# Shared PSUM bank, one more early projection tile, and another order of the late norm parts in a two-layer encoder step

### Which function is being tuned?

```python
# layer 0: chunked band attention; layer 1: gMLP with a spatial gate
xp = xp + mixer(rms_norm(xp, ln_mix[i]));  xs = xs + mixer(rms_norm(xs, ln_mix[i]))
xp = xp + conv_ffn(rms_norm(xp, ln_ffn[i]), ...);  xs = xs + conv_ffn(rms_norm(xs, ln_ffn[i]), ...)
# the attention mixer ends in   return o @ w_o, k, v
# the gMLP mixer ends in        return (u * mixed) @ w_out
def conv_ffn(h, hist, w_up, conv_w, conv_b, w_down):
    a = h @ w_up
    ...
    return (jax.nn.silu(gate) * val) @ w_down, full[:, -(CONV_W - 1):]
def rms_norm(x, g):
    xf = x.astype(jnp.float32)
    return (xf * lax.rsqrt(jnp.mean(xf * xf, axis=-1, keepdims=True) + EPS) * g).astype(x.dtype)
```

### What does the change do?

In attention's projection the tiles get new places: tiles 0 and 1 share bank 4, tiles 2 and 3 share bank 0, each tile in a half of its own. Only the half at the front starts a bank, and VectorE waits for the second tile of a bank before it adds the first. Six tiles instead of five are begun early; the new one goes between the two heads' turns of the last pair. The sums of squares move to later tiles. In both turns VectorE makes a tile's late low part before the next weight split; for the last tile ScalarE makes the high part before the square, and its table of roots is loaded at the head of the stage (of both down projections too). The last two sums of squares follow the first up unit's high products instead of standing before the last of them. `start` and `stop` mark the first and last matmul of an accumulation.

```diff
@@ -652,8 +652,8 @@
                 if j == len(blocks) - 1:
                     mm.then_inc(pv_done, 1)
 
-    WO_BANKS = (4, 0, 1, 2, 3, 5, 6, 4)
-    WO_EARLY = 5
+    WO_PLACES = ((4, 0), (4, 1), (0, 0), (0, 1), (1, 0), (2, 0), (3, 0), (5, 0))
+    WO_EARLY = 6
     WO_PACE = 2
 
     def wo_pe(pe, d, pairs):
@@ -661,18 +661,18 @@
         n = U_WO + d
         pe.wait_ge(raw_in[raw_slot(n)], 16 * loads_to(n))
         pe.wait_ge(gaps, 1)
-        pe.wait_ge(o_out, pairs[-1] + 1)
+        bank, side = WO_PLACES[d]
         for k in pairs:
-            mm = pe.matmul(psum[:, WO_BANKS[d], :N0], w_raw[raw_slot(n)][:, k * P:(k + 1) * P],
-                           o_full[:, k, :], start=k == 0, stop=k == PAIRS - 1)
+            pe.wait_ge(o_out, k + 1)
+            mm = pe.matmul(psum[:, bank, side * N0:(side + 1) * N0], w_raw[raw_slot(n)][:, k * P:(k + 1) * P],
+                           o_full[:, k, :], start=k == 0 and side == 0, stop=k == PAIRS - 1,
+                           skip_group_check=True)
         return mm
 
     def wo_rest_pe(pe):
         for d in range(KT):
-            if d == KT - 1:
-                pe.wait_ge(wo_out, 1)
             wo_pe(pe, d, range(PAIRS - 1, PAIRS) if d < WO_EARLY else range(PAIRS)).then_inc(unit_used, 1)
-            norm0.sums(pe, {4: (0, 1), 5: (2,), 6: (3, 4), 7: (5,)}.get(d, ()))
+            norm0.sums(pe, {5: (0, 1), 6: (2, 3), 7: (4, 5)}.get(d, ()))
 
     def attention_pe(pe):
         for r in range(3):
@@ -691,23 +691,25 @@
             turn_pe(pe, 4 * p)
             if more:
                 proj_pe(pe, p + 1, 1)
+            else:
+                wo_pe(pe, 1, range(PAIRS - 1))
             turn_pe(pe, 4 * p + 1)
             if more:
                 scores_pe(pe, 2 * p + 1)
                 proj_pe(pe, p + 1, 2)
             else:
                 pe.wait_ge(max_done, ITEMS - 1)
-                wo_pe(pe, 1, range(PAIRS - 1))
+                wo_pe(pe, 2, range(PAIRS - 1))
             weigh_pe(pe, 2 * p)
             turn_pe(pe, 4 * p + 2)
             if not more:
-                wo_pe(pe, 2, range(PAIRS - 1))
+                wo_pe(pe, 4, range(PAIRS - 1))
             turn_pe(pe, 4 * p + 3)
             if not more:
                 pe.wait_ge(max_done, ITEMS)
-                wo_pe(pe, 3, range(PAIRS - 1))
+                wo_pe(pe, 5, range(PAIRS - 1))
         weigh_pe(pe, 2 * PAIRS - 1)
-        wo_pe(pe, 4, range(PAIRS - 1))
+        wo_pe(pe, 3, range(PAIRS - 1))
 
     O_PIECES = ((0, GAP0, 0), (GAP0, NQ, GAP0 + 2))
 
@@ -937,10 +939,10 @@
                 self.late.brief_act(act, d)
 
         def act_after(self, act):
-            sqrt_table(act)
+            if self.late:
+                self.late.high(act, KT - 1)
             self.squares(act, KT - 1)
             if self.late:
-                self.late.high(act, KT - 1)
                 self.late.brief_act(act, KT - 1)
             self.root(act)
 
@@ -1075,10 +1077,10 @@
             for k in range(KT):
                 if i in (0, 2 * LATE):
                     source.ready(pe, k)
-                if i == 0 and k == KT - 1:
-                    self.norm.last_sums(pe)
                 pe.matmul(out[:, :2 * n], w[k][0], source.hl[:, k, :, :], start=k == 0, stop=False,
                           skip_group_check=True)
+            if i == 0:
+                self.norm.last_sums(pe)
             for k in range(KT):
                 mm = pe.matmul(out[:, :n], w[k][1], source.b[:, k, :], start=False, stop=k == KT - 1,
                                skip_group_check=True)
@@ -1151,6 +1153,7 @@
                     act.wait_ge(prod_done, c3 + 1)
                     act.activation(act_hl[:, j - 3, 0, :m], prod[:, c3 % 2, :m], ACT.Copy).then_inc(act_hi, 1)
                     act.activation(act_b[:, j - 3, :m], prod[:, c3 % 2, :m], ACT.Copy).then_inc(act_bf, 1)
+            sqrt_table(act)
             for d in range(KT):
                 splits.up_to(self.down0 + last_part(d) + DOWN_LEAD)
                 if d:
@@ -1400,8 +1404,8 @@
         for d in range(KT):
             dve.wait_ge(unit_used, U_GO + d + 1)
             dve.tensor_tensor(x1[:, d, :], x1[:, d, :], psum[:, d % 4, :N1], ALU.add).then_inc(go_out, 1)
-            splits.up_to(U_UP1 + 1 + d)
             norm_out.dve_beside(dve, d)
+            splits.up_to(U_UP1 + 1 + d if d < KT - 1 else 0)
         norm_out.dve_after(dve)
 
 
@@ -1485,9 +1490,13 @@
         dve.wait_ge(v_stored, 16)
         for d in range(KT):
             dve.wait_ge(unit_used, U_WO + d + 1)
-            dve.tensor_tensor(x0[:, d, :], x0[:, d, :], psum[:, WO_BANKS[d], :N0], ALU.add).then_inc(wo_out, 1)
-            splits.up_to(U_UP0 + 1 + max(0, d - WO_PACE))
+            bank, side = WO_PLACES[d]
+            if d in (0, 2):
+                dve.wait_ge(unit_used, U_WO + d + 2)
+            dve.tensor_tensor(x0[:, d, :], x0[:, d, :], psum[:, bank, side * N0:(side + 1) * N0], ALU.add)\
+                .then_inc(wo_out, 1)
             norm0.dve_beside(dve, d)
+            splits.up_to(U_UP0 + 1 + max(0, d - WO_PACE) if d < KT - 1 else 0)
         norm0.dve_after(dve)
         dve.wait_ge(par_in, 48)
         ffn0.dve(dve, splits, norm_v)
```

### What does the profiler show before the change?

The page is one execution under the profiler, slowest core; times in us unless marked ns, Lnnn a source line. Parts: engine busy times, 40 slices in busy tenths (PEclk is TensorE's granted clock), DMA queues, the critical chain, the costliest instruction groups (busy, mean ns, idle before and its releaser), DMA issues.

```text
span 606.7 us, 11834 instructions; the slowest of 8 cores (604.4 to 606.7 us)
## 1 busy us (share of the span) xinstructions
PE 582.2 (96%) x4439; PEld 488.6 (81%) x4448; DVE 445.2 (73%) x947; ACT 376.4 (62%) x791; POOL 39.8 (7%) x77
## 2 busy tenths in 40 slices
PE   5999999999999999899999999999999999999895
PEld 3565577888888879799999897985577899999794
DVE  5752137788787873689999999974186689998993
ACT  5542245465565543878877887864094778888761
POOL 0320001122121110000000000010000000000000
PEclk9999999999999999989999999999999999999898
DMA  8571431244333272966676766999239889998911
GB/s 244 154 229 53 134 114 59 81 123 118 88 118 99 86 185 90 264 197 209 228 262 254 241 228 200 294 331 306 97 100 326 248 280 311 304 315 281 307 52 37
DMA packets 35128, 116.02 MB, mean 191 GB/s; under 512 B 4672, under 2 KB 5856, under 8 KB 34944
## 3 DMA queue, kind: packets, MB, share of 16 engines
q1 hardware_dynamic: 31168, 102.46, 52.5%
q0 software_dynamic: 3712, 12.66, 7.2%
q10 hardware_dynamic: 192, 0.15, 0.1%
HBM read 113.34 MB, written 1.92 MB: 190 GB/s over the span
## 4 chain that ended last, share of the span: by engine, by line
PE 78%; ACT 8%; DVE 8%; issue 3%; DMA 2%; DVEq 0%; ACTq 0%; SPq 0%
PE psum L441 10%; PE psum L1080 8%; PE psum L840 7%; PE psum L1069 7%; PE psum L1083 4%; PE psum L443 4%; PE psum L489 4%; PE psum L844 4%; PE psum L490 3%; PE psum L633 3%; PE psum L491 3%; PE psum L650 3%; PE psum L612 3%; ACT b_hi L284 3%; PE psum L1312 2%
## 5 line engine op out<-in xcount | busy, mean ns | idle before, releaser
L289 DVE TENSOR_TENSOR a_lo<-a_raw,a_hi 128x1024 bf16<-128x1024 f32 (+2 forms) x64 | 67.8, 1077 | 52.7 <-ACT a_hi L284 52.7
L289 DVE TENSOR_TENSOR b_lo<-b_raw,b_hi 128x1024 bf16<-128x1024 f32 (+1 forms) x62 | 72.0, 1190 | 21.4 <-ACT b_hi L284 21.4
L284 ACT ACTIVATE a_hi<-a_raw 128x1024 fp32r<-128x1024 f32 (+2 forms) x64 | 58.8, 942 | 39.3 <-PE psum L491 32.4
L441 PE MATMUL psum<-gx,a_hi 128*128 128x384 f32 (+1 forms) x384 | 65.1, 321 | 0.0
L284 ACT ACTIVATE b_hi<-b_raw 128x1024 fp32r<-128x1024 f32 (+1 forms) x62 | 61.7, 1032 | 1.4 <-DMA b_raw<-in_w_up 1.4
L441 PEld LDWEIGHTS psum<-gx,a_hi 128*128 128x128 f32 x384 | 58.9, 189 | 4.2 <-issue 3.3
L1143 ACT ACTIVATE conv_t<-psum,taps 128x194 f32<-128x194 f32 (+1 forms) x88 | 38.1, 483 | 32.3 <-DVE psum L1192 32.3
L1080 PE MATMUL psum<-h_hl,b_hi 128*128 128x392 f32 (+1 forms) x296 | 56.3, 332 | 0.0
L1202 DVE SCALAR_TENSOR_TENSOR conv_t<-psum,taps,conv_t 128x194 f32<-128x194 f32 (+1 forms) x176 | 55.8, 381 | 0.0
L489 PE MATMUL psum<-a_hi,gx 128*128 128x512 f32 x90 | 52.1, 579 | 0.0
L1080 PEld LDWEIGHTS psum<-h_hl,b_hi 128*128 128x128 f32 x296 | 46.6, 188 | 0.3 <-DVE conv_t L1202 0.2
(11 more groups left out here) (202 smaller groups left out, 1200.1 us busy)
## 6 DMA issues: line engine op xcount, KB each, us to landing
b_raw<-in_w_up SPq DMA_DIRECT2D x49, 512.0 KB, 7.3
a_raw<-in_w_up SPq DMA_DIRECT2D x24, 512.0 KB, 7.9
a_raw<-in_w_kq SPq DMA_DIRECT2D x16, 512.0 KB, 4.1
b_raw<-in_w_down SPq DMA_DIRECT2D x16, 512.0 KB, 5.6
extra_raw<-in_w_up SPq DMA_DIRECT2D x15, 512.0 KB, 5.5
b_raw<-in_w_g SPq DMA_DIRECT2D x13, 512.0 KB, 6.4
a_raw<-in_w_down SPq DMA_DIRECT2D x12, 512.0 KB, 6.3
a_raw<-in_w_v SPq DMA_DIRECT2D x16, 256.0 KB, 5.4
```

Source lines behind the costliest of these rows:

```text
L284: act.activation(w_hi[s][:, :width], w_raw[r][:, :width], ACT.Copy).then_inc(hi_made, 1)
L289: engine.tensor_tensor(w_lo[s][:, :width], w_raw[r][:, :width], w_hi[s][:, :width], ALU.subtract)\
L441: pe.matmul(out, weights(n, k)[0], gx[:, part, k, cols], start=part == 0 and k == 0, stop=False)
```

### How long did it take before?

| | |
|---|---|
| measured time, median of 3 | 609.22 us (609.18 to 610.36) |
| profiled execution, own time | 608.48 us |
| its span, slowest core (all cores) | 606.7 us (604.4 to 606.7) |
| busy: TensorE matmul, weight load | 582.2 us (96%), 488.6 us (81%) |
| busy: VectorE, ScalarE, GpSimd | 445.2 us (73%), 376.4 us (62%), 39.8 us (7%) |
| chain that ended last | PE 78%, ACT 8%, DVE 8%, issue 3%, DMA 2% |

### Did it help?

The kernel now needs 0.75% more time.

The changed kernel took 614.19 us (median of four, 612.78 to 614.65) against 609.22 us before: a ratio of 1.0075, with a 95% interval of 1.0054 to 1.0096. It is slower by about 4.6 us by this ratio (5.0 us between the medians), where 1.5 us faster had been forecast. Executions in which some cores ran at a lower clock and took some per cent longer are left out everywhere, and of two profiles that are of such an execution only stretches ahead of 470 us are read, where no core shows this yet.

A forecast was written before the change was run, and what follows sets the result against it. The prediction took TensorE to wait on short chains rather than its own matmuls where the change acts; 0.2 us (attention turn) plus 1.35 us (gMLP turn) gave 1.55 us saved, so 607.7 us, range 606.2 to 609.2 us.

The forecast's parts named there:

- the strongest way to a slower time: Both down projections: table load delays splits 1.3 us each, attention turn loses a further 1 us; 611.0 us, slower 0.06.
- the late loads: Attention turn: slots for the next weights are freed by the projection rest's first units, which come 1.4 us later.
- the 1.1 us gained by the sixth early tile: Last pair: filler in TensorE's 1.10 us gap; pair ends about 1.4 us later, projection's rest is 2.5 us shorter.
- The last tile's add: Attention turn: VectorE's add into x, behind the weight splits, moves from 255.82 us to about 257.1 us.
- The forecast of 0.2 us saved: Attention turn: loss from later loads and gains from earlier high part and moved sums nearly cancel, about 0.2 us saved.
- The gMLP turn: End of gMLP turn: without table load and square before the high part, TensorE's 1.50 us idling shrinks, 1.35 us saved.

### Why was the prediction wrong?

**The main cause.** The table load of the square root was moved to the head of both down projections, in front of splits that TensorE waits for. With both loads put back the kernel took 609.87 and 608.95 us instead of 614.19 us, level with the 609.22 us of the kernel before, so without the two loads the loss is gone. With the first load alone put back it took 610.18 us (median of three), 4.0 us less; 3.1 us of these stand in the first down projection itself. The loads alone, added to the kernel before, made it slower by a factor of 1.0087 (1.0031 to 1.0143).

**How it costs.** The load takes 1.28 us and its activation another 0.20 us, in a place where ScalarE, VectorE and TensorE hang on one chain: split, low part, product. TensorE's wait in the first down projection rose from 0.62 to 2.13 us. That is half of it: on the one core where the clock stayed up the projection took 51.00 us against 49.48 us. On the other 15 of 16 cores that had this wait the granted clock fell to 1.2 GHz, on five of them during the wait and on ten within 1.5 us of its end, and the projection took 52.5 us or more; without the load it fell there on 2 of 40 cores. When six spare matmuls filled 1.53 us of the wait, the clock stayed at 2.4 GHz on all eight cores, and the 1.56 us came back. The Trainium skill, in "TensorE: Matmul & The Clock Gate", section "What's actually happening", says that "the default state is throttled, and activity releases the throttle"; the trace agrees, with the clock at 1.00 where the wait was filled and 0.53 where it was not (core 3, 378 to 381 us). On the load, the Trainium skill's page "ScalarE: Activation LUTs", section "What ACT_TABLE_LOAD costs", states about 1283 ns and a drain of about 1380 ns with it. The trace agrees on the first (1.28 us) and not on the second: the load starts 0.02 us after the activation ahead of it ends, and the next split 1.40 us after the load does, its 0.20 us activation included. By the page's sum of 2.66 us the wait would, as an estimate, be over a microsecond longer than it is; the measurement decides.

**The step that failed: the table load's new place was left out of the sum.** The prediction knew of it, as the strongest way to a slower time, with the load's 1.3 us in each down projection and 611.0 us as the result, and gave all slower outcomes 0.06. But the forecast itself put the load at nothing, and gave no reason. The profile before had TensorE waiting there for the very splits (0.62 us), so there was no slack to hide a load in. ScalarE had time where the kernel before loads this table, behind the first down projection and right ahead of the next norm's root: on core 0 the load began at 421.7 us, and ScalarE then stood idle for 12.75 us until TensorE's sums let the root start:

```profile
435.74 0.40 ACT L1015 ACTIVATE tok_rs<-psum,eps_col 128x1 f32<-128x1 f32 x2 [12.75 <-PE psum L1007]
```

The slower case was also priced too low. It took the load's length alone, 1.3 us, where the wait grew by 1.51 us and the half clock doubles that in the first down projection; and its terms, taken from 607.7 us, add up to 611.3 us, not 611.0 us. What the attention turn lost (1.28 us in the profile) the gMLP turn nearly gave back (1.22 us). In the second down projection the load cost 1.50 us in the profile: TensorE waits there for ScalarE's square afterwards, so a half clock falls into a later wait, and ScalarE's delay is what counts. Two things show it: the kernel before took 39.72 to 39.75 us there on three cores with the half clock and four without it, and with the load in place and spare matmuls in the wait, four cores on which the clock stayed up took 41.2 us all the same.

**The attention turn: the late loads came as forecast, a lower clock was left out.** The prediction said that the 1.1 us gained by the sixth early tile would not last, because the weight slots are freed later. TensorE indeed ended the projection 1.7 us earlier (35.46 us after the last query product, 37.16 us before), and the first low product of the up projection came later, not earlier (42.9 us against 41.9 us, medians of the two profiles). The last tile's add was forecast at 257.1 us and came at 257.4 us; that is the slowest core of either run, and by the medians of the eight cores it came 0.9 us later than before, not 1.3 us. The forecast of 0.2 us saved was too good: the stretch up to the first down projection is 1.28 us longer in this profile, and 0.56 us over all cores of all runs that have the changed tiles (140.62 against 140.06 us). With the tiles put back and only the order of late parts, squares and sums changed it is 138.91 us, so the tiles cost about 1.7 us and the order gains about 1.2 us. Both are differences of medians of cores that lie 2 to 3 us apart. About 1.5 us of the 1.7 us stand already at the last tile's add. That the later slots are the reason is read from the trace (the first late split at 248.6 us instead of 246.8 us, behind a load both times); no run isolated it from the other sums and the shared banks. Another part of the miss is TensorE's clock: where it stays up, the first low product follows the last tile's add by 2.51 to 2.53 us in the new order, against 3.03 to 3.13 us in the kernel before. In the profile of the changed kernel the granted clock fell to 1.2 GHz on all eight cores there, at the end of a wait of 1.5 to 2.3 us ahead of the seventh high product or up to 1.7 us behind it (0.51 of 2.4 GHz from 258.5 to 261.5 us on core 5), and the same stretch took 2.59 to 3.36 us. It fell there on 13 of 32 cores in the four other profiles with the changed tiles, and on one of eight in the kernel before. So the lower clock took up to 0.85 us, more than the new order gains in that stretch.

**The gMLP turn: right.** Forecast 1.35 us saved, measured 1.22 us (2.09 us instead of 3.31 us from the last gMLP product to the first low product). The rows show the reason given: the high part comes first, with no table load in front of it, and of TensorE's wait 0.31 us are left.

**What the change could have given.** With the tiles and both loads of the down projections put back, the rest of it is faster than before: a ratio of 0.9974 (0.9957 to 0.9991), 607.9 us as the median of six.

### What carries over to other kernels?

A table load that is moved off one path can land on another: before placing it, look at what its engine does next there, and whether some engine already waits for that; it should go where the engine is idle, as the 12.75 us here. A new wait of TensorE can cost twice, once as a wait and once as half clock behind it, unless the next stretch waits for another engine anyway. And a filler that shortens TensorE's work can gain nothing if it delays the release of buffers that the next stage's loads wait for.

### What did the runs show of the hardware that had not been expected?

With a wait of 2.13 us in the first down projection the lower clock came on 15 of 16 cores, during the wait or just behind it, while waits of 0.39 and 0.62 us in the same place had it behind them on 2 of 40. Where it came during the wait, on five cores, the projection took 53.4 to 53.9 us. One such fall cost 1.56 us where TensorE sets the pace (52.56 against 51.00 us), and nothing in the second down projection of the kernel before, where the cores took 39.72 to 39.75 us with it and without it, except for the one where it came latest (41.28 us).
